# Gate and latent projections in one stage, and a later transposition of the maxima in latent attention

**Trace summary.** One profiled execution on the slowest core, in us unless ns is written; L12 is line 12 of the kernel. 1 busy time (PEld: TensorE's weight loads), 2 busy tenths in 40 slices (PEclk: granted clock), 3 DMA queues, 4 the chain that ended last, 5 costly groups with the idle time before them and its releaser, 6 DMA issues. The chain is left out here.

```text
span 2999.6 us, 36896 instructions
## 1 busy us (share of the span) xinstructions
PE 2634.3 (88%) x12888; PEld 2094.7 (70%) x12888; DVE 1479.4 (49%) x2708; ACT 1181.2 (39%) x1692; POOL 463.7 (15%) x373
## 2 busy tenths in 40 slices
PE   4999799998759999999279998889897978899998
PEld 3887666668648888888257886578797865555578
DVE  3542811113469999999431332666422034555523
ACT  5222411102337777877341441222413134344531
POOL 0000000000004323433010541141210000022220
PEclk8999899998969999999689999899898988999999
DMA  3110021103359999998452772656621221000131
GB/s 96 36 49 22 5 67 42 43 15 119 115 192 389 379 378 379 373 388 339 182 145 91 192 222 66 167 132 155 132 92 36 78 59 29 8 12 15 40 103 60
DMA packets 263102, 408.14 MB, mean 136 GB/s; under 512 B 86107, under 2 KB 179931, under 8 KB 262844
## 3 DMA queue, kind: packets, MB, share of 16 engines
q1 hardware_dynamic: 230768, 334.45, 33.9%
q0 software_dynamic: 20784, 54.62, 5.8%
q10 hardware_dynamic: 11420, 17.32, 2.0%
HBM read 354.85 MB, written 66.46 MB: 140 GB/s over the span
## 5 line engine op out<-in xcount | busy, mean ns | idle before, releaser
L3226 ACT ACTIVATE lattn_pT<-ps 128x512 f32<-128x512 f32 (+1 forms) x160 | 92.0, 576 | 185.5 <-PE ps L3169 184.5
L157 DVE TENSOR_TENSOR moe_wg_low<-moe_wg_raw,moe_wg_high 128x1024 fp32r<-128x1024 f32 x128 | 148.3, 1220 | 20.1 <-ACT moe_wg_high L1359 20.0
L157 DVE TENSOR_TENSOR moe_wd_low<-moe_wd_raw,moe_wd_high 128x1024 fp32r<-128x1024 f32 x128 | 150.9, 1223 | 8.4 <-ACT moe_wd_high L1359 8.4
L3183 PE MATMUL ps<-lattn_pT,c_v 128*65 128x512 f32 (+3 forms) x384 | 149.7, 485 | 0.0
L157 DVE TENSOR_TENSOR moe_wu_low<-moe_wu_raw,moe_wu_high 128x1024 fp32r<-128x1024 f32 x128 | 148.3, 1221 | 1.4 <-ACT moe_wu_high L1359 1.1
L150 PE MATMUL ps<-ab_h,abp_w 128*128 128x512 f32 x336 | 134.9, 401 | 3.5 <-DVE abp_w L157 3.5
L151 PE MATMUL ps<-ab_h,abp_w 128*128 128x512 f32 x336 | 134.3, 400 | 0.0
L152 PE MATMUL ps<-ab_h,abp_w 128*128 128x512 f32 x336 | 134.2, 399 | 0.0
L2416 PE MATMUL ps<-att_qx,att_kx 65*128 65x256 f32 (+1 forms) x512 | 116.3, 362 | 15.6 <-DVE att_sT L2611 15.6
L1359 ACT ACTIVATE moe_wg_high<-moe_wg_raw 128x1024 fp32r<-128x1024 f32 x128 | 125.0, 1055 | 10.7 <-DMA moe_wg_raw<-in_w_e_gate_dram 10.7
L1359 ACT ACTIVATE moe_wd_high<-moe_wd_raw 128x1024 fp32r<-128x1024 f32 x128 | 128.1, 1053 | 0.0
(11 more groups left out here) (552 smaller groups left out, 7704.9 us busy)
## 6 DMA issues: line engine op xcount, KB each, us to landing
moe_wg_raw<-in_w_e_gate_dram SPq DMA_DIRECT2D x128, 512.0 KB, 6.3
moe_wu_raw<-in_w_e_up_dram SPq DMA_DIRECT2D x128, 512.0 KB, 6.3
moe_wd_raw<-in_w_e_down_dram SPq DMA_DIRECT2D x128, 512.0 KB, 7.0
qk_parts<-abp_high POOLq DMA_DIRECT2D x58, 256.0 KB, 12.3
qk_parts<-abp_full POOLq DMA_DIRECT2D x58, 256.0 KB, 12.1
abp_raw<-in_ab_w_in_dram SPq DMA_DIRECT2D x22, 512.0 KB, 5.4
proj_w_raw<-in_w_in_dram SPq DMA_DIRECT2D x20, 512.0 KB, 4.0
merge_raw<-in_w_in_dram SPq DMA_DIRECT2D x16, 512.0 KB, 6.1
```

The lines of the kernel that those rows point to most:

```text
L157: return dve.tensor_tensor(low, x, high.bitcast(F32), ALU.subtract)
L3183: mm = pe.matmul(ps[0:C_V + 1, acc + half, q0 + skip - half * HALF:HALF], v, pT[:, g % SUMS, off + skip:off + n], start=(b == 0), stop=(j ...
L3226: act.activation(pT[:, g % SUMS, 0:total], ps[:, 4 + g % 2, 0:total], ACT.Exp, scale=C_SCALE).then_inc(e_done, 1)
```

**Old kernel.**

- time, median of 3 runs: 3005.37 us (2997.33 to 3008.29)
- time of the profiled execution: 3001.33 us
- its span: 2999.6 us
- TensorE busy: 2634.3 us (88%)
- VectorE busy: 1479.4 us (49%)
- ScalarE busy: 1181.2 us (39%)
- gate: first product starts, last Silu starts: 2308.8 us, 2397.8 us
- latents: first product starts, transpositions start: 2402.9 us, about 2453.3 us

**Task.**

```python
def mla_layer(h, positions, w_in, q_norm, w_qb, kv_norm, w_kvb, w_out):
    splits = list(np.cumsum([C_Q_RANK, C_KV_RANK, C_ROPE]))        # 256, 128, 32
    c_q, c_kv, k_pe, z = jnp.split(h @ w_in, splits, axis=-1)      # z: 1024 columns
    q = (rmsnorm_2(c_q, q_norm) @ w_qb).reshape(b, s, C_HEADS, C_NOPE + C_ROPE)
    kv = (rmsnorm_2(c_kv, kv_norm) @ w_kvb).reshape(b, s, C_HEADS, C_NOPE + C_V)
    ...
    q_pe = rope(q_pe, cos, sin)
    k_pe = rope(k_pe[:, :, None], cos, sin)[:, :, 0]
    ...                             # causal softmax attention, 16 heads
    return (o * jax.nn.silu(z)) @ w_out
```

**Modification.** It has two parts. The first makes one stage of `gate` and `latents`. The products come in the order: gate units 0 to 11, the 8 latent tiles, gate units 12 to 15, then the transpositions. The latent weights are loaded and split between the gate's first units; the stores of the residual rows are issued behind the third gate load instead of behind the last; the weights `w_kvb` are loaded once gate unit 13 is done; the gate's weight buffers lie in memory that later tensors use.

The second moves each head's "row" in `latent_attention` from the step of the next head's k0 and k1 to three steps later (two for the first such head), where it stands between the next head's maxima products 1 and 2. Before it, "row" waited for k1 to be taken; after it, "row" waits only for product 0 to be taken. Product 2, which before waited for product 0, waits for "row" to be taken.

```diff
-def latents(nc, K, C, h, w_in, q_norm, kv_norm, positions, inv_freq):
+def gate_latents(nc, K, C, h, oT, w_in, q_norm, kv_norm, positions, inv_freq, x_dram):
...
+        raw_loaded, w_high, w_split = [sc.sem("raw0"), sc.sem("raw1")], sc.sem("lat_high"), sc.sem("lat_split")
+        n_loads = 4
+        wkv_loaded = sc.sem("wkv_loaded")
+        x_stored, done, out_sem = sc.sem("x_stored"), sc.sem("done"), sc.sem("out")
+        stride = (C["cqT_at"] - C["wkv_at"]) // 4
+        apart = nc.alloc_sbuf_tensor_at("gate_w", [P, 2, stride], F32R, offset=C["wkv_at"])
+        gw = apart[:, :, 0:2 * KT * P].rearrange("p s (a k c) -> p s a k c", a=2, k=KT)
+        graw = nc.alloc_sbuf_tensor_at("gate_raw", [P, 3, KT, P], F32, offset=C["ckvT_at"])
+        W = {"raw": graw, "w": gw, "slots": 2, "loaded": [sc.sem(f"w{i}") for i in range(3)], "high": sc.sem("w_high"), "split": sc.sem("w_split"),
+             "used": done, "used_at": [2 * n + 2 for n in range(KT)], "steps": [16 * (n // 3 + 1) for n in range(KT)]}
+        UNITS, EARLY = 2 * KT, 12
...
-                for k in range(KT):
+                def load_gate(j):
+                    if j >= 3:
+                        sp.wait_ge(W["split"], j - 2)
+                    sp.dma_start(graw[:, j % 3, :, :], tiled_rows(w_in[:, C_LAT + j * P:C_LAT + (j + 1) * P])).then_inc(W["loaded"][j % 3], 16)
+
...
+                for j in range(3):
+                    load_gate(j)
+                for t in range(NT):
+                    sp.dma_start(x_dram[t * P:(t + 1) * P, :], K["X"][:, t, :]).then_inc(x_stored, 16)
+                load_gate(3)
+                load_latent(0)
+                load_latent(1)
...
-                sp.dma_start(C["wkv"][:, :], C["w_kvb"]).then_inc(loaded, 16)
+                load_gate(4)
+                load_gate(5)
+                load_latent(2)
+                load_latent(3)
+                load_gate(6)
+                load_latent(4)
+                load_latent(5)
+                load_gate(7)
+                load_latent(6)
+                load_latent(7)
+                sp.wait_ge(done, 2 * 6 + 2)
+                sp.dma_start(C["wkv"][:, :], C["w_kvb"]).then_inc(wkv_loaded, 16)
+                sp.wait_ge(wkv_loaded, 16)
+                sp.wait_ge(x_stored, 16 * NT)
...
+                def gate(u):
+                    j, half = u // 2, u % 2
+                    pe.wait_ge(W["split"], j + 1)
+                    cols = slice(half * HALF, (half + 1) * HALF)
+                    for k in range(KT):
+                        mm = multiply_split(pe, ps[:, u % 8, :], (gw[:, j % 2, 0, k, :], gw[:, j % 2, 1, k, :]), (h[:, 0, k, cols], h[:, 1, k, cols]),
+                                            k == 0, k == KT - 1)
+                    mm.then_inc(done, 1)
+
+                for u in range(EARLY):
+                    if u >= 8:
+                        pe.wait_ge(out_sem, u - 7)
+                    gate(u)
+                pe.wait_ge(w_split, KT)
                 for t in range(NT):
+                    pe.wait_ge(out_sem, 8 + t + 1 if t < EARLY - 8 else EARLY)
                     cols = slice(t * P, (t + 1) * P)
                     for k in range(KT):
-                        if t == 0:
-                            pe.wait_ge(w_split, k + 1)
                         mm = multiply_split(pe, ps[:, t, 0:C_LAT], (h[:, 0, k, cols], h[:, 1, k, cols]), (w[:, 0, k, :], w[:, 1, k, :]), k == 0, k == KT - 1)
                     mm.then_inc(made, 1)
+                for u in range(EARLY, UNITS):
+                    pe.wait_ge(copied, u % 8 + 1)
+                    gate(u)
                 pe.wait_ge(copied, NT)
                 pe.wait_ge(roped, 1)
                 for t in range(NT):
                     pe.wait_ge(scaled, 2 * t + 2)
+                    if t >= 4:
+                        pe.wait_ge(out_sem, EARLY + t - 4 + 1)
                     for j in range(3):
                         pe.transpose(ps[:, t, j * P:(j + 1) * P], ck[:, t, j * P:(j + 1) * P], ident[:, :])
                     pe.transpose(ps[0:C_QK, t, 3 * P:4 * P], kp[:, t, :], ident[:, :]).then_inc(turned, 1)
 
...
-                    act.activation(w[:, 0, k, :], raw[:, k % 2, :], ACT.Copy).then_inc(w_high, 1)
+                def gate(u):
+                    act.wait_ge(done, u + 1)
+                    if u % 2 == 1 and u // 2 + 2 < KT:
+                        high_weights(act, W, u // 2 + 2)
+                    act.activation(oT[:, u // 2, (u % 2) * HALF:(u % 2 + 1) * HALF], ps[:, u % 8, :], ACT.Silu).then_inc(out_sem, 1)
+
+                high_weights(act, W, 0)
+                high_weights(act, W, 1)
+                for u in range(EARLY):
+                    gate(u)
+                    if 1 <= u <= KT:
+                        k = u - 1
+                        act.wait_ge(raw_loaded[k % 2], 16 * (k // 2 + 1))
+                        act.activation(w[:, 0, k, :], raw[:, k % 2, :], ACT.Copy).then_inc(w_high, 1)
+                act.wait_ge(x_stored, 16 * NT)
...
                 act.activation(std[:, :, :], var[:, :, :], ACT.Sqrt).then_inc(std_ready, 1)
+                for u in range(EARLY, UNITS):
+                    gate(u)
...
                 link.n = 1
-                for k in range(KT):
-                    dve.wait_ge(w_high, k + 1)
-                    low_part(dve, w[:, 1, k, :], raw[:, k % 2, :], w[:, 0, k, :]).then_inc(w_split, 1)
+                low_weights(dve, W, 0)
+                low_weights(dve, W, 1)
+                for u in range(EARLY):
+                    if u % 2 == 1 and u // 2 + 2 < KT:
+                        low_weights(dve, W, u // 2 + 2)
+                    if 1 <= u <= KT:
+                        k = u - 1
+                        dve.wait_ge(w_high, k + 1)
+                        low_part(dve, w[:, 1, k, :], raw[:, k % 2, :], w[:, 0, k, :]).then_inc(w_split, 1)
                 dve.wait_ge(loaded, 16 * n_loads)
...
         for h in range(1, C_HEADS):
-            items += [(h, "k0"), (h, "k1")] + ([(h - 1, "row")] if h > 1 else []) + [(h, i) for i in range(NT)]
+            items += [(h, "k0"), (h, "k1"), (h, 0), (h, 1)] + ([(h - 1, "row")] if h > 1 else []) + [(h, i) for i in range(2, NT)]
         items.append((C_HEADS - 1, "row"))
...
             if h > 1:
-                step_items[first].append(number(h - 1, "row"))
+                step_items[first + (2 if h < 3 else 3)].append(number(h - 1, "row"))
             for i in range(NT):
                 step_items[first + (1 + i // 2 if h < 3 else max(2, 1 + i))].append(number(h, i))
-        step_items[NGH * (C_HEADS - 2) + 1].append(number(C_HEADS - 1, "row"))
+        step_items[NGH * (C_HEADS - 2) + 4].append(number(C_HEADS - 1, "row"))
         for g in range(NG):
...
         def slot_free(n):
             what = items[n][1]
-            return n - 1 if what in ("k1", 1, 2, 3) else n
+            return n - 1 if what in ("k1", 1, 3) or what == 2 and items[n - 1][1] == 1 or what == "row" and items[n - 1][1] == 1 else n
...
-                    gate(nc, K, h, oT, w_c, C_LAT, "cz", x4_dram)
-                    latents(nc, K, C, h, w_c, A["c_q_norm_2"][0], A["c_kv_norm_2"][0], A["positions_2"][0], inv_freq)
+                    gate_latents(nc, K, C, h, oT, w_c, A["c_q_norm_2"][0], A["c_kv_norm_2"][0], A["positions_2"][0], inv_freq, x4_dram)
```

More of the change, by code:

```diff
@@ L2703, in latents @@
         sc = Scope(nc, ctx, "lat")
-        raw = sc.sb("raw", [P, 2, C_LAT])
-        w = sc.sb("w", [P, 2, KT, C_LAT], F32R)
+        raw = sc.sb("lat_raw", [P, 2, C_LAT])
+        w = sc.sb("lat_w", [P, 2, KT, C_LAT], F32R)
         ck = K["X"][:, :, 0:C_LAT]
@@ L2717, in latents @@
         cs, sn = C["cos"], C["sin"]
-        raw_loaded, w_high, w_split = [sc.sem("raw0"), sc.sem("raw1")], sc.sem("w_high"), sc.sem("w_split")
-        n_loads = 5
+        raw_loaded, w_high, w_split = [sc.sem("raw0"), sc.sem("raw1")], sc.sem("lat_high"), sc.sem("lat_split")
[9 more added lines that the diff above has]
+        UNITS, EARLY = 2 * KT, 12
         with nc.Block() as block:
@@ L2722, in _, with load_latent @@
             def _(sp):
-                for k in range(KT):
+                def load_gate(j):
+                    if j >= 3:
+                        sp.wait_ge(W["split"], j - 2)
+                    sp.dma_start(graw[:, j % 3, :, :], tiled_rows(w_in[:, C_LAT + j * P:C_LAT + (j + 1) * P])).then_inc(W["loaded"][j % 3], 16)
+                def load_latent(k):
                     if k >= 2:
@@ L2751, in _ @@
             def _(act):
-                for k in range(KT):
-                    act.wait_ge(raw_loaded[k % 2], 16 * (k // 2 + 1))
-                    act.activation(w[:, 0, k, :], raw[:, k % 2, :], ACT.Copy).then_inc(w_high, 1)
+                def gate(u):
[12 more added lines that the diff above has]
+                act.wait_ge(x_stored, 16 * NT)
                 act.wait_ge(ang_ready, 1)
```

**Predicted.** Where the change acts, TensorE was taken to set the end, busy for 88.73 of the gate's 89 us. 3005 less 20.5 (merged stage) and 12 (later transposition) gave 2972 us, between 2961 and 2986.

**After the run.** Faster: a run takes 1.2% less time than it did.

| | before | after |
|---|---|---|
| time, median | 3003.15 us (4 runs, 2997.33 to 3008.29) | 2963.52 us (4 runs, 2962.59 to 2966.95) |
| ratio to before, 95% interval | | 0.9877 (0.9858 to 0.9895) |
| time of the profiled execution | 3001.33 us | 2962.59 us |
| its span | 2999.6 us | 2960.9 us |
| TensorE busy | 2634.3 us | 2618.3 us |

A forecast was written before the change was run, and what follows sets the result against it.

The forecast's parts named there:

- The latent tiles: Merged stage: with weights ready and clock up, eight tiles take 35 us, replacing 5.1 us idle and a 45 us stretch.
- The norm chain: End of the latent stage: the chain hides behind gate units 12 to 15, removing 4.5 us of nearly idle TensorE.
- the transpositions and their copies: Behind the latent tiles and norm chain: the transpositions and the copies behind them stay as before.
- The transposition: Attention: 14 waits of 1.46 us for VectorE's second key subtraction go, net 0.95 us each, about 12 us.
- The new wait: Attention: product 2 must wait until VectorE has taken the row, 0.27 us and two handovers, an estimated 0.5 us.
- some loss: Attention: an unexplained deduction from 14 times 0.95 us, leaving a gain of about 12 us.
- The feared way: Gate: residual stores take 54 us, fourth load lands some 18 us late, clock halves, second gain lost: about 3010 us.

**Why the prediction was right.**

**The outcome.** 2972 us was forecast, with 2961 to 2986 as the range; 2963.5 us was measured. The main cause is the merged stage: with it alone, and the attention as before, the kernel took 20.9 us less (2980.0 against 3000.9 us). The later transposition alone gave 13.1 us. Both together gave 39.6 us between medians, 32 to 43 us by the interval.

**The latent tiles, predicted 16 us, measured 14.8.** The prediction read the 45 us stretch as half clock for 14 us and full clock behind, and priced eight tiles at full clock at 35 us. The trace of before, cut at the change of clock, shows 15 us at 0.50 and then 1.00, and after the change the tiles took 36.2 us at 1.00. The 35 us was a little low because the full-clock part held 6.8 tiles and not seven. From the gate's end the tiles had taken 51.0 us. The difference has three parts: 5.1 us idle between the stages; 3.4 us in three further waits for weights that came one block at a time; and 6.3 us, nearly all of it from the half clock (TensorE was busy for 11.6 of the 15 us, and half of that is 5.8 us). One gap doesn't explain the last part: with all weights ready and a single gap of 4.7 us made ahead of the tiles, the clock was at 0.50 for 3.3 us only, worth 1.7 us. In the three kernels whose first tile has further waits of 1.0 to 1.3 us it was at 0.50 for 15 to 16 us. So the waits between the first products are what held it down. The Trainium skill, in "TensorE: Matmul & The Clock Gate", Part 1, says that the throttled state is the default and that activity releases it; the 3.3 us of dense products against the 15 us of interrupted ones agree with that.

**The norm chain, predicted 4.5 us, measured 4.1.** The chain of instructions on VectorE and ScalarE that ends the latent stage hid behind the last four gate units as forecast: TensorE is busy for 21.70 of 21.70 us there. With all gate units put ahead of the tiles, the chain was exposed again as a wait of 4.1 us. What the prediction said would stay, the transpositions and their copies, did not quite: they took 9.5 us instead of 11.0, because VectorE had already scaled the eight tiles and could start copying at once. That is 1.5 us that the sum lacked. The three sizes are 14.8, 4.1 and 1.5 us, and by its positions the stage gained 20.7 us. The prediction had 20.5, so its total is closer than its terms: the missing 1.5 us were offset by tiles and a chain priced 1.6 us too high together.

**The transposition, predicted 12 us.** The transposition was to stop waiting for VectorE's second key subtraction, at the price of a wait of maxima product 2 for the transposed row. The new wait was foreseen at 0.5 us and came out at 0.37 us; the old one was 1.46 us. Fourteen times the difference is 15.3 us, and the attention got 12.6 us shorter, because the busy time of the same products rose by about 3.5 us at the same time. The prediction put the gain at 0.95 us a head, 13.3 us, less "some loss" of 1.3 us. The wait gave more (1.09 us a head) and the loss was twice as large (2.7 us), so the 12 us are close by luck in their sizes, while the waits were read rightly. With the transposition moved by one step only, where no product has to wait for it, the kernel gained 17.6 us instead of 13.1, and the attention was 4.1 us shorter than with the change's place. That shows the waits to be the cause.

**The feared way.** The stores of the residual rows, 4.2 MB ahead of the load of the fourth block of gate weights, were priced at the 77 GB/s of the gate's stretch. That was an average over a stretch with a DMA share of 0.24, and no rate that the queue is held to: after the change, from 2300 to 2316 us, where the stores run, 310 to 419 GB/s were moved. TensorE had no wait at all in the gate; it was busy for 66.00 of the first 66 us.

**The rest of the difference.** 8.5 us lie between forecast and median. The reference point moved by 2.2 us (3005.4 to 3003.2). The two profiled executions differ by 5.4 us before the gate's first product, in code that was not changed. In the seven traces of this case that product starts anywhere from 2301.0 to 2309.5 us, and two kernels with identical code up to there stand 4.3 us apart (2305.2 and 2309.5). So most of this part can be variation between executions. But the four kernels with the merged stage start it at 2301.0 to 2305.4 us and the three without at 2305.2 to 2309.5, so a share of the change in it isn't excluded by these traces. The forecast had no term for it.

**What to carry to other kernels.**

Between two stages that share an engine's operands, look for what the second one has to fetch and for the chain at its end that no product covers: products of the first stage can be split around it, so that its weights arrive behind some and its chain runs behind the others. Price weights that arrive block by block at more than their waits: here 8.5 us of waits took 6 us of clock with them. When an instruction waits at each turn of a loop for another engine, one step later may be all it needs; put it where the next user of its buffer is a whole step away, or a smaller wait takes the old one's place. Before a difference of a few microseconds between two traces is read as an effect, look at how far two traces of the same code lie apart: here 4 us at the gate's start, and 4 us in the attention.

**What the runs showed of the hardware.**

After 4.7 us idle, ten dense products, 3.3 us, ran at 1.2 GHz before the clock was back at 2.4 GHz; with three further waits of 1.0 to 1.3 us inside the first tile it took 15 to 16 us, in three traces. A lower clock in a stretch that another engine paces cost nothing: transpositions and copies took 11.1 us with a clock of 0.61 in their first 7 us, and 11.0 us with 0.82. Stores of 4.2 MB queued ahead of a load, with 310 to 419 GB/s moved in that time, held up no product. And taking 15.6 us of idle time out of TensorE's attention stretch made it only 12.0 us shorter, since the same 1336 products were busy 3.6 us longer; the cause of this stays open.
